# Second block of x loaded earlier, a quarter-length sequence DFT, a refilled end of the recurrent stage, and a last block written in two halves

## What was changed

Six parts. (1) At the start the third x load (block 0) is issued without the wait on a Fourier weight, and that block is added, squared, summed and normalised before the modulation values. (2) The sequence DFT goes from 1024 to 512 rows for each table: VectorE folds once more (`quad`), and outputs are computed by parity (even and odd positions) rather than by halves; the separate middle output of four groups is one step. (3) The DFT steps of head 0 are spread over convolutions and projections. (4) Heads 6 and 7: `gate2(7, ...)`, `in_y(7, ...)` and the first `gate1` steps are placed otherwise, the first 16 `gate1` steps use six PSUM banks rather than two, and `gate1(2)` and `gate1(3)` come ahead of `out_proj(0)` and `out_proj(1)`. (5) ScalarE's order follows, with `square` split from `decay`; VectorE's `scan(7, 0)` is earlier. (6) The last block's `down`, residual, norm and output are done for tokens 0 to 255 and then for 256 to 511.

```diff
+PART = (slice(0, 512), slice(0, 512), slice(0, 512), slice(0, 256), slice(256, 512))
+G1B = (4, 5, 0, 1, 2, 3)
+    def g1_bank(i):
+        return banks[G1B[i % 6] if i < 16 else 4 + i % 2]
 # SyncE
         load_x(0)
         load_x(1)
+        load_x(2)
         e.wait_ge(d_wf[1], 16)
-        load_x(2)
         load_x(3)
 # TensorE
         def chan_dft(n):
-            e.wait_ge(v_fold, 8 + 2 * (g + 1))
+            e.wait_ge(v_quad, 4 * (g + 1))
 ...
         def seq_dft(n):
-            for i in range(8):
-                e.matmul(banks[6][:], lhsT=Z[:, i, g, 0:128], rhs=ctab[:, kb, i, :], start=i == 0, stop=False)
-            e.wait_ge(a_zm, 1)
-            e.matmul(banks[6][:], lhsT=zmid[...], rhs=odd[...], start=False, stop=True)
+            for i in range(4):
+                ins = e.matmul(banks[6][:], lhsT=Z[:, 4 * par + i, g, 0:128], rhs=ctab[:, par, i, :], ...)
+            if par == 0:
+                e.wait_ge(a_zm, 1)
+                ins = e.matmul(banks[6][:], lhsT=zmid[...], rhs=midrow[0:1, :], start=False, stop=True)
             if n > 0:
                 e.wait_ge(v_yf, 2 * n)
-            for i in range(8):
-                ins = e.matmul(banks[7][:], lhsT=Z[:, i, g, 128:256], rhs=stab[:, kb, i, :], ...)
-            if kb == 1:
-                e.wait_ge(a_p, n + 1)
-                for i in range(8):
-                    ins = e.matmul(banks[6][:, 0:1], lhsT=Z[:, i, g, 0:128], rhs=alt[:, 0:1], ...)
+            for i in range(4):
+                ins = e.matmul(banks[7][:], lhsT=Z[:, 4 * par + i, g, 128:256], rhs=stab[:, par, i, :], ...)
 ...
+        norm_sum(2, (0, 2))          # ahead of the modulation matmuls
 ...
             if h == 7:
-                for b in range(4):
-                    in_y(7, b)       # now one in each step of gates(7, 1, b)
-                gate2(7, 0)          # now at the end of head 6
-                gate2(7, 1)
 ...
             if h == 7:
-                gate1(0, range(4))
+                gate1(0, (0, 1))
+                gate2(7, 2)
+                gate2(7, 3)
+                gate1(0, (2, 3))
 ...
         lru_out(0)
+        gate1(2, range(8))
         out_proj(0)
-        gate1(2, range(8))
         lru_out(1)
+        gate1(3, range(8))
         out_proj(1)
-        gate1(3, range(8))
 ...
-        sum3(3)
+        for j in range(8):
+            down(4, j)
+            if j == 1:
+                sum3(3)
+        sum3(4)
 # VectorE
+        def quad(g):
+            e.wait_ge(v_fold, 8 + 2 * (g + 1))
+            cos_high = bass.AP(eh[g], 511, [[512, 128], [-1, 511]])
+            sin_high = bass.AP(oh[g], 511, [[512, 128], [-1, 511]])
+            e.tensor_tensor(out=ue[g][:, 1:512], in0=el[g][:, 1:512], in1=cos_high, op=ALU.add)
+            e.tensor_tensor(out=ue[g][:, 513:1024], in0=el[g][:, 1:512], in1=cos_high, op=ALU.subtract)
+            e.tensor_tensor(out=uo[g][:, 1:512], in0=ol[g][:, 1:512], in1=sin_high, op=ALU.subtract)
+            e.tensor_tensor(out=uo[g][:, 513:1024], in0=ol[g][:, 1:512], in1=sin_high, op=ALU.add)
 ...
+        for i in range(2):
+            add_pos(2, i)
         normalise(1)
+        reduce(2)
+        normalise(2)
 ...                                  # modulation values, modulate(0, ...)
-        add_pos(2, 0)
-        add_pos(2, 1)
-        reduce(2)
 ...
         for g in range(4):
             fold(3, g)
+        quad(0)
         for b in range(5):
             conv_out(0, b)
+            if b == 1:
+                quad(1)
 ...
+        quad(2)
         for b in range(5):
             x_out(1, b)
+            if b == 1:
+                quad(3)
 ...
-        final(3)
+        for j in range(8):
+            residual2(4, j)
+            if 2 <= j < 6:
+                final(3, (2 * j - 4, 2 * j - 3))
+        final(4, range(8))
```

More of the change, by code:

```diff
@@ L126, in build_program @@
     uo = [at("uo%d" % g, [128, 1024], BF16, R2 + (4 * g + 2) * KB) for g in range(4)]
+    el = [at("el%d" % g, [128, 512], F32, R2 + (56 + 2 * g) * KB) for g in range(4)]
+    ol = [at("ol%d" % g, [128, 512], F32, R2 + (64 + 2 * g) * KB) for g in range(4)]
+    eh = [at("eh%d" % g, [128, 512], F32, R1 + (16 + 2 * g) * KB) for g in range(4)]
+    oh = [at("oh%d" % g, [128, 512], F32, R1 + (24 + 2 * g) * KB) for g in range(4)]
     o = R2 + 16 * KB
@@ L220, in build_program @@
     d_out = [sem("d_out%d" % i) for i in range(4)]
+    d_last = [sem("d_last%d" % i) for i in range(4)]
     d_pos2 = sem("d_pos2")
@@ L250, in piece, with piece4 @@
         ring.append((s, n))
-    def piece4(kind, i):
+    def piece4(kind, i, bs=range(4)):
         s = {"fo": v_t2, "g2": a_g2, "uy": a_uy}[kind]
-        for b in range(4):
+        for b in bs:
             piece(kind, 4 * i + b, s, 4 * i + b + 1)
@@ L273, in build_program @@
             piece4("fo", 5)
-        piece4("g2", h)
+        piece4("g2", h, range(2 if h == 7 else 0, 4))
         piece_mod(h, 1)
@@ L278, in build_program @@
         piece_mod(h, 2)
+        if h == 6:
+            piece4("g2", 7, range(2))
     assert mods_before(7, 2) == 16
@@ L349, in sp_prog @@
             e.dma_start(out=x2b[:], in_=x1_d[b][:, 4:8, :]).then_inc(d_x1r[1], 16)
[L350 to L354, removed]
+        for p in range(3, 5):
+            for i in range(4):
+                e.wait_ge(v_fin, 8 * p + 2 * (i + 1))
+                xx = x2a[3] if i < 2 else x2b
+                j = 2 * (i % 2)
+                done = d_out[i] if p == 3 else d_last[i]
+                e.dma_start(out=out_d[3][:, 2 * i:2 * i + 2, PART[p]], in_=xx[:, j:j + 2, PART[p]]).then_inc(done, 16)
         for i in range(4):
             e.wait_ge(d_out[i], 64)
+            e.wait_ge(d_last[i], 16)
     def pe_prog(e):
@@ L388, in in_four @@
                         e.wait_ge(v_hm, k + 1)
-                    elif g == 0 and n >= 2 and k >= 6:
-                        e.wait_ge(v_hm, 2 * n + k - 1)
+                    elif g == 0 and n == 3 and k >= 6:
+                        e.wait_ge(v_hm, k + 3)
                     elif g == 0:
@@ L394, in in_four @@
                 ins.then_inc(pe_u, 1)
[L395 to L398, removed]
+                if n == 3 and g == 0:
+                    norm_sum(4, range(4))
         def in_x(h, b):
@@ L448, in seq_dft, with seq_middle @@
                 e.wait_ge(d_tab[1], 16)
[L449 to L453 removed]
+            for i in range(4):
+                ins = e.matmul(banks[6][:], lhsT=Z[:, 4 * par + i, g, 0:128], rhs=ctab[:, par, i, :], start=i == 0,
+                               stop=par == 1 and i == 3)
+            if par == 0:
+                e.wait_ge(a_zm, 1)
+                ins = e.matmul(banks[6][:], lhsT=zmid[0:1, g * 128:(g + 1) * 128], rhs=midrow[0:1, :], start=False, stop=True)
+            ins.then_inc(pe_p, 1)
             if n > 0:
                 e.wait_ge(v_yf, 2 * n)
[L456 to L457 removed]
+            for i in range(4):
+                ins = e.matmul(banks[7][:], lhsT=Z[:, 4 * par + i, g, 128:256], rhs=stab[:, par, i, :], start=i == 0,
+                               stop=i == 3)
             ins.then_inc(pe_q, 1)
[L459 to L463 removed]
+        def seq_middle():
+            e.wait_ge(a_p, 8)
+            for g in range(4):
+                for i in range(4):
+                    e.matmul(banks[6][:, g:g + 1], lhsT=Z[:, i, g, 0:128], rhs=alt[:, 0:1], start=i == 0, stop=False)
+                ins = e.matmul(banks[6][:, g:g + 1], lhsT=zmid[0:1, g * 128:(g + 1) * 128], rhs=midrow[0:1, 0:1],
+                               start=False, stop=True)
+            ins.then_inc(pe_ny, 1)
         def gates(h, d, b):
@@ L532, in gate1 @@
                 for k in range(8):
-                    ins = e.matmul(banks[4 + i % 2][:], lhsT=wg1[dc // 4][:, dc % 4, k, :], rhs=hT[:, b, k, :], start=k == 0,
+                    ins = e.matmul(g1_bank(i)[:], lhsT=wg1[dc // 4][:, dc % 4, k, :], rhs=hT[:, b, k, :], start=k == 0,
                                    stop=k == 7)
@@ L539, in lru_out @@
                 i = 8 * b + dc
-                if b > 0 and dc == (2 if b == 3 else 0):
+                if b > 0 and dc == 2:
                     sum2(b - 1)
@@ L600, in down, with sum3 @@
             for f in range(32):
-                if j == 0:
-                    e.wait_ge(v_1, 32 * b + (FORD.index(f) if b == 0 else f) + 1)
-                ins = e.matmul(banks[W2B[i % 3]][:], lhsT=w2[:, j, f, :], rhs=hid[:, f, :], start=f == 0, stop=f == 31)
+                if j == 0 and p < 4:
+                    e.wait_ge(v_1, 32 * p + (FORD.index(f) if p == 0 else f) + 1)
+                ins = e.matmul(banks[W2B[i % 3]][:, 0:cs.stop - cs.start], lhsT=w2[:, j, f, :], rhs=hid[:, f, cs],
+                               start=f == 0, stop=f == 31)
             ins.then_inc(pe_2, 1)
-        def sum3(b):
-            if b == 0:
+        def sum3(p):
+            cs = PART[p]
+            if p == 0:
                 e.wait_ge(a_rt2, 4)
             else:
-                e.wait_ge(a_rt3, b)
```

(166 more changed lines are left out.)

139 lines of the change are left out of this document (70 added, 69 removed).

## The program it belongs to

```python
x = x + grid_pos_embed(n_lat)
h = rms_norm(x, g_mix) * (1 + sc1) + sh1                # sh1, sc1, ... = silu(c) @ w_mod + b_mod
ux, uy, uf, ug = split(h @ w_in)                        # 1024, 1024, 512, 2048 columns
xc = depthwise_conv(ux)                                 # width 4
y_lru = bidirectional gated linear scan of xc           # 8 heads of 128 channels
y_a = (y_lru * gelu(uy)) @ w_lru_out
y_b = real(fft2(uf, over 2048 positions and 128 channels of each of 4 groups)) @ w_f_out
g = sigmoid(ug)
x = x + gt1 * ((g[:, :1024] * y_a + g[:, 1024:] * y_b) @ w_out)
h2 = rms_norm(x, g_mlp) * (1 + sc2) + sh2
x = x + gt2 * (square(relu(h2 @ w1)) @ w2)              # 4096 hidden columns
out = rms_norm(x, g_final)
```

## Where the time went without the edit

| what | before |
|---|---|
| median of 3 runs | 1085.23 us |
| lowest, highest | 1084.09, 1218.96 us |
| the profiled execution: time, span | 1083.89 us, 1082.4 us |
| span of the eight cores | 1076.0 to 1082.4 us |
| granted TensorE clock, mean of each core | 0.970 to 0.977 |
| busy: TensorE, VectorE, ScalarE, GpSimd | 92%, 50%, 46%, 15% |

### One profiled run, no edit

How to read it: one execution, slowest core, us unless ns; L and a number is a source line. 1 busy time by engine, 2 the same in 40 slices (tenths; PEclk the granted TensorE clock), 3 DMA queues, 4 the chain that set the end, 5 groups by cost and what they waited for, 6 DMA issues and landing times.

```text
span 1082.4 us, 14344 instructions; the slowest of 8 cores (1076.0 to 1082.4 us)
## 1 busy us (share of the span) xinstructions
PE 995.3 (92%) x4892; PEld 449.9 (42%) x4892; DVE 536.9 (50%) x699; ACT 495.7 (46%) x672; POOL 160.0 (15%) x166
## 2 busy tenths in 40 slices
PE   2589999999999888898999999999999999999995
PEld 0334443444444333343444444444444444444442
DVE  5588544787878594545547742124212421233123
ACT  3375563988898797512444453103310331023201
POOL 4011200552255100107071001000000000000000
PEclk9589999999999899898999999999999999999998
DMA  9975003547554430494243999911020102001201
GB/s 228 189 233 125 11 12 48 71 57 98 69 65 63 55 48 16 60 204 172 71 164 64 196 208 154 214 21 78 1 78 1 65 14 79 1 20 59 79 1 78
DMA packets 21495, 93.81 MB, mean 87 GB/s; under 512 B 2481, under 2 KB 5169, under 8 KB 13874
## 3 DMA queue, kind: packets, MB, share of 16 engines
q0 software_dynamic: 12960, 45.09, 27.8%
q1 hardware_dynamic: 8466, 47.81, 12.3%
HBM read 121.20 MB, written 16.78 MB: 127 GB/s over the span
## 4 chain that ended last, share of the span: by engine, by line
PE 75%; DMA 7%; DVE 7%; issue 5%; ACT 3%; POOL 1%; DVEq 0%; SPq 0%; ACTq 0%; POOLq 0%
PE bank L603 20%; PE bank L588 20%; PE bank L509 5%; PE bank L490 4%; PE bank L563 4%; PE bank L412 3%; PE bank L533 3%; PE bank L475 3%; DMA wma<-wma 3%; DMA xp<-x 2%; PE bank L393 2%; PE bank L424 2%; PE bank L498 2%; PE bank L550 1%; PE bank L457 1%
## 5 line engine op out<-in xcount | busy, mean ns | idle before, releaser
L588 PE MATMUL bank<-hT,w_s 128*128 128x512 bf16 x1024 | 222.3, 379 | 0.0
L603 PE MATMUL bank<-hid,w_s 128*128 128x512 bf16 x1024 | 221.7, 379 | 0.0
L588 PEld LDWEIGHTS bank<-hT,w_s 128*128 128x128 bf16 x1024 | 100.2, 98 | 122.2 <-issue 2.3
L603 PEld LDWEIGHTS bank<-hid,w_s 128*128 128x128 bf16 x1024 | 100.2, 98 | 120.8
L877 ACT ACTIVATE hid<-bank 128x512 bf16<-128x512 f32 x128 | 76.3, 596 | 133.4 <-PE bank L588 133.2
L1206 DVE TENSOR_TENSOR hid<-hid 128x512 bf16<-128x512 bf16 x128 | 53.6, 424 | 141.4 <-ACT hid L877 141.4
L1410 POOL TENSOR_SCALAR dg<-identf_s,vecs 128x128 bf16<-128x128 f32 x32 | 66.9, 2103 | 28.3 <-PE bank L424 28.3
L563 PE MATMUL bank<-mg,wout_s 128*128 128x512 bf16 x256 | 59.2, 388 | 10.0 <-DVE xp L1181 8.8
L490 PE MATMUL bank<-hT,wg_s 128*128 128x512 bf16 x256 | 61.5, 386 | 5.5 <-ACT g2b L827 3.9
L533 PE MATMUL bank<-hT,wg_s 128*128 128x512 bf16 x256 | 59.2, 392 | 5.9 <-ACT g L843 5.9
L412 PE MATMUL bank<-hT,wx 128*128 128x512 bf16 x256 | 57.5, 379 | 0.0
(11 more groups left out here) (153 smaller groups left out, 1248.5 us busy)
## 6 DMA issues: line engine op xcount, KB each, us to landing
w_s<-w POOLq DMA_DIRECT2D x16, 1024.0 KB, 28.4
xb<-x SPq DMA_DIRECT2D x8, 1024.0 KB, 11.5
wmb_s<-wmb POOLq DMA_DIRECT2D x16, 512.0 KB, 7.5
xp<-x SPq DMA_DIRECT2D x8, 1024.0 KB, 9.1
x_scr<-xp SPq DMA_DIRECT2D x8, 1024.0 KB, 10.6
wma<-wma POOLq DMA_DIRECT2D x4, 1024.0 KB, 20.4
x2a<-x_scr SPq DMA_DIRECT2D x4, 1024.0 KB, 5.3
x2b<-x_scr SPq DMA_DIRECT2D x4, 1024.0 KB, 8.2
```

Of the source, the lines that this page charges most:

```text
L588: ins = e.matmul(banks[W1B[i % 4]][:], lhsT=w1[:, ff, k, :], rhs=hT[:, b, k, :], start=k == 0, stop=k == 7)
L603: ins = e.matmul(banks[W2B[i % 3]][:], lhsT=w2[:, j, f, :], rhs=hid[:, f, :], start=f == 0, stop=f == 31)
```

## Forecast, written ahead of the run

TensorE was taken to bound the kernel nearly everywhere (92% busy). Terms -12 (sequence DFT), +5 (second fold), -4 (start), -10 (recurrent end) and -3.5 (tail) sum to -24.5, 1085.2 to 1060.7 us; given as 1060, range 1050 to 1072.

## Timing with the edit

Run time went down by 0.86%.

The changed kernel takes 1075.43 us (median of 5 runs, 1072.94 to 1078.01) against 1084.53 us before. The ratio is 0.9914, interval 0.9902 to 0.9926: faster by 0.9%, where 2.3% was forecast, and so inside the 2% to which the forecast gave 0.34. Times are medians over all runs of a kernel, and some of them, that of the kernel before too, include a run in which the cores of one die had a lower granted clock (1218.96 us for the kernel before); the ratios leave such runs out. The profiled execution took 1073.98 us, with a span of 1072.4 us on its slowest core, and mean clocks of 0.967 to 0.975.

What follows compares the result with a forecast made beforehand.

Steps and rivals of the forecast that it cites:

- the 2% to which the forecast gave 0.34: Whole kernel: time within 2% of before, chance 0.34, against 0.63 for faster by over 2% and 0.03 for slower.
- the +5 us for the second fold: Fourier branch: sixteen VectorE operations, 11 us, ahead of the channel DFT that waits for them; counted as +5 us.
- the -4 us for the start: Start: first projection some 7 us later, but block 0 already normalised and projections without gaps; -4 by the Fourier inputs' end.
- The sequence DFT: forecast -12: Sequence DFT on the chain: 68 of 136 matmuls vanish, 14.7 us, of which 12 us is counted as saved.
- a tighter head 0: Head 0: gets tighter for ScalarE and VectorE, so 12 us is counted of the sequence DFT's 14.7 us.
- The end of the recurrent stage: forecast -10: End of recurrent stage: out_proj's 6.2 us wait closes, and most of gate1's up to 4.0 us; -10 us.
- out_proj's 6.2 us wait for the added x: End of recurrent stage: closes with gate1(2), about 14 us of matmuls, ahead of out_proj(0).
- The tail: forecast -3.5: Tail: halving columns behind the last matmul saves about 4.5 us of 13.8, half-width matmuls cost about 1; -3.5 us.
- The way that the prediction named to the other side: Not faster by 2%: delayed modulation weights and second fold both on the chain, DFT bounded by two PSUM banks; about 1075 us.
- +12 where it counted +1: Start and second fold together: +12 us if both land on the chain, against +1 in the forecast sum.
- the 3 us for the banks: Sequence DFT: bounded by its two PSUM banks, named without a size of its own in the case of about 1075 us.

## Review

### Why the prediction was wrong

The forecast was 1060 us (range 1050 to 1072), the time 1075.43 us. The main cause of the small gain: two costs stand on the chain ahead of the parts that won. Loading block 0 ahead of the modulation weights costs 6 us (with the start put back as before the change the kernel took 1069.46 us), and the second fold on VectorE costs 11 us (with it left out, so that the Fourier branch holds other values, 1064.25 us). Without both the kernel took 1058.85 us, 25.9 us under the kernel before. The forecast had 25.5 us for the three parts that are left then, the sequence DFT, the end of the recurrent stage and the tail. So these held in sum, and the two steps that failed are the +5 us for the second fold and the -4 us for the start. By the profiled executions of the kernel before and of the changed kernel, slowest cores:

- **The sequence DFT: forecast -12, measured -16.0 in the DFT and +5.2 behind it, -10.8 in all.** The prediction took 68 of 136 matmuls of 0.216 us off, 14.7 us, and kept 12 for a tighter head 0. The mechanism was right. The eight steps take 17.5 us instead of 31.0, 1.7 us of this a wait for a PSUM bank, and with the waits and the work between them it takes 33.7 us instead of 49.7 from the middle row of head 0 to the first gate behind the DFT. The middle outputs didn't go: one step of 1.2 us took the place of four of 0.2 us. The discount was too small: ScalarE's two square roots with their table load, 5.8 us, used to run while TensorE still had projections and two DFT steps to do, and now TensorE waits 3.9 us for ScalarE. With the lower clock behind the wait, 5.2 us went back by the first step of the next head. With the roots earlier in ScalarE's order, most of the wait moved to the last DFT copy (2.1 us), and the time of that kernel can't be told from that of the changed one.
- **The second fold: forecast +5, measured +10.5 in the traces and 11.2 on the chip.** The size of the work was right (16 operations of 0.68 to 0.77 us, 11 us; with the time by which they overlap, 0.60 us from start to start). The failed step is "I count +5": it took half of that as hidden. VectorE takes its work in the order of its program, and the first four of the operations begin at 106.7 us, as soon as the last first fold is done, while TensorE waits for them from 107.0 us on. TensorE waited 5.3 us for the fold's outputs and 2.1 us for a copy queued behind them, and nearly all the rest of the 10.5 us is the lower clock behind these waits, 0.86 on the mean from 100 to 125 us where it was 1.00 with the fold left out. The busy share that the prediction quoted (80%) is that of 81 to 108 us. All but four of the operations ran between 112 and 130 us, where the kernel before shows VectorE at 5 tenths, and that didn't hide them either.
- **The start: forecast -4 by the end of the Fourier inputs, measured +6.** The prediction had the first projection some 7 us later, for 2 MB ahead of the modulation weights, and more than that given back by projections without gaps. The transfer did become longer: the first projection is some 5 us later by this alone (53.69 us with the early load alone, 49.02 us with the whole start put back). The failed part is a term put at nothing: block 0 is summed and normalised in front of the modulation values on TensorE and on VectorE, and this delays the first projection by another 9.4 us. The projections then do run nearly without gaps, 41 us instead of 51, but this only pays back those 9.4 us: of the 15.0 us by which the first projection came later, 6.1 are left at the first convolution. The delay by the transfer stays to the end: 1076.07 us with the early load alone, 1069.46 us without.
- **The end of the recurrent stage: forecast -10, measured -11.6, for another reason than half of it claimed.** The refilled heads 6 and 7 with six PSUM banks are where it came: from the Fourier output at the end of head 6 to lru_out(0) TensorE's waits fell from 9.0 to 2.7 us, and the slow matmuls behind them, some 4.5 us, went too, 10.8 us together. This part was read from the two traces and not run by itself, so the shares of the fillers and of the banks stay open. The prediction also had out_proj's 6.2 us wait for the added x close when gate1(2) goes ahead of it. It closed, but on the slowest core it was worth nothing: from 455 to 620 us TensorE waits 11.2 us for other engines where it waited 10.3, and with the old order put back the time is 1074.53 us.
- **The tail: forecast -3.5, measured -3.0.** Eight final scalings of half width end at 1069.9 us, 7.2 us behind the last of the down projections, where they ended 10.7 us behind it, and eight half-width matmuls take 0.87 us, as eight of 256 columns had shown. The tail too was read from the traces and not run by itself.

The lines behind this. TensorE in heads 6 and 7, kernel before (timeline), two waits of 3.5 and 4.0 us and slow matmuls behind them (8 in 3.44 and 16 in 6.44 us, where 8 take 1.89 and 16 take 3.62 us otherwise):

```profile
421.60 3.44 PE L490 MATMUL bank<-hT,wg_s 128*128 128x512 bf16 x8 [3.49 <-ACT g2b L827]
...
436.09 6.44 PE L533 MATMUL bank<-hT,wg_s 128*128 128x512 bf16 x16 [4.02 <-ACT g L843]
```

The longest wait for ScalarE in that stretch of the kernel after, and one half of a DFT step, four matmuls where the earlier trace rows have eight:

```profile
447.16 14.23 PE L554 MATMUL bank<-hT,wg_s 128*128 128x512 bf16 x64 [1.06 <-ACT g L873]
```

```profile
137.19 1.03 PE L459 MATMUL bank<-ctab_s,Z 128*128 128x512 bf16 x4
```

The last operation of the first `quad` on VectorE, kernel after, for which TensorE's step of 109.37 us, shown at the end, waits:

```profile
108.54 0.69 DVE L1138 TENSOR_TENSOR uo<-ol,oh 128x511 bf16<-128x511 f32 x1
```

The last four scalings of the tail (timeline, VectorE, kernel after), at 1.67 us for four against the 2.73 us of before:

```profile
1068.23 1.67 DVE L1296 SCALAR_TENSOR_TENSOR x2b<-x2b,vecs,sq 128x256 f32<-128x256 f32 x4
```

The way that the prediction named to the other side was this one: the delayed weights and the fold both on the chain, +12 where it counted +1, with a DFT bounded by its two PSUM banks, about 1075 us. The mechanism of the two costs came as told there. That the time came out the same is in part luck: +12 for +1 gives 1071.7 us, and the 3 us for the banks had no row. The two costs were 16.6 us together, and the banks did not bound the DFT (TensorE waited 1.7 us for them); the wait for ScalarE took their place. It was given as the less likely case because the two costs were each halved or offset without a row that showed the slack.

### What to carry to other kernels

Work moved from TensorE to an engine that runs in order is hidden only if that engine sits idle at this place, and for another reason than that it waits for TensorE: look for such idle time in front of its rows in the stretch itself, not at its busy share, and without such a row count the work in full. A transfer put ahead of the one that the chain waits for can make that one longer (here by 5 us), and what it makes ready early pays only if something later on the chain was waiting for it; work that it lets run early costs its own time if it stands ahead of what the chain waits for. Where three terms of a sum come out and the time doesn't, look at the terms that were set off against each other: here +5 and -4, which came to 16.6 us. A wait that is closed by swapping two blocks of work is a gain only if what comes behind them, through the engines that feed both, moves as well.

### What the runs showed of the hardware

- A VectorE operation with two inputs in SBUF slows beside GpSimd. Normalising 128x512 f32 takes 0.68 us alone and 1.53 to 1.75 us where it runs wholly beside GpSimd's additions of positions; an operation of the same time that reads one input from PSUM kept its 0.67 to 0.69 us. The Trainium skill, page "SBUF — State Buffer", section "Who interferes with whom", says that a VectorE instruction with two SBUF inputs contends with a GpSimd instruction that reads SBUF; the trace agrees, with 1.53 us beside GpSimd against 0.68 us without it.
- A gap on TensorE can cost more than its length. Behind the 2.4 us wait for the fold, four convolution matmuls of 512 columns took 1.91 us at the lower of the two clocks (1.2 GHz), where they took 1.03 us before the change at the higher one (2.4 GHz). Not each gap did this: behind the waits of 1.9 us at 124.2 us and of 1.0 us at 130.6 us the granted clock was 1.00. The Trainium skill, page "TensorE: Matmul & The Clock Gate", section "Part 1: The HAM clock gate", says that the throttled clock is the default and that activity releases it; the trace agrees, with a mean granted clock of 0.86 from 100 to 125 us and 1.00 with the fold left out.
- A 2 MB load on one queue, issued ahead, made a 4 MB load on another longer by 5 us: with it the last piece landed 35.1 us after its issue, without it (the whole start put back) 30.1 us, and over the eight cores 34.5 to 38.0 us against 29.2 to 30.8 us.

The wait and the slow matmuls behind it, in the timeline of TensorE of the changed kernel:

```profile
109.37 0.27 PE L445 MATMUL bank<-fcm,ue 128*128 128x128 bf16 x1 [2.37 <-DVE uo L1138]
...
109.75 1.91 PE L434 MATMUL bank<-uxp,dg 128*128 128x512 bf16 x4
```
